# Moving the k mix, its square and a weight split forward inside the RWKV head-pair loop of a two-block kernel

### What does this kernel compute?

```python
def rwkv7_time_mix(z, mu, w0, w2, a0, a2, g2, k_k, k_a, r_k, gn_w, gn_b):
    zs = z + (jnp.pad(z, ((0, 0), (1, 0), (0, 0)))[:, :S] - z) * mu
    r, k, v, wd, ad, gd = _split(zs, (RW_DIM, RW_DIM, RW_DIM, DECAY_RANK, ICLR_RANK, GATE_RANK))
    w = -jax.nn.softplus(-(w0 + jnp.tanh(wd) @ w2)) - 0.5
    decay = jnp.exp(-jnp.exp(w.astype(jnp.float32)))
    iclr = jax.nn.sigmoid(a0 + ad @ a2)
    g = jax.nn.sigmoid(gd) @ g2
    kk = heads(k * k_k)
    kk = kk / jnp.maximum(jnp.sqrt(jnp.sum(kk * kk, axis=-1, keepdims=True)), 1e-12)
    k = k * (1.0 + (iclr - 1.0) * k_a)
    rh, kh, vh, ah = heads(r), heads(k), heads(v), heads(iclr)
    y = rwkv7_scan(rh, heads(decay), kh, vh, -kk, kk * ah)
    ...
```

### What does the change do?

For pair p+1, VectorE does the k mix and kkr right behind the decay scan (between levels 0 and 1) rather than between levels 1 and 2, and the r mix moves from behind level 2 to behind level 1. ScalarE computes the square of kkr ahead of the exponentials en and f behind level 1, rather than behind level 2. GpSimd no longer waits for the XT addition of level 0 ahead of its first weight split. The step tables follow the new order. `rwkv_prep_act` holds the square, `rwkv_exps_act` the exponentials, `rwkv_kk_dve` kkr.

```diff
--- before.py
+++ after.py
@@ -444,10 +444,10 @@
 GEMM = Steps("r", "k", "w", "a", "g", "v", first=("k", "r", "w", "a", "g", "v"))
 EV = Steps("r", "k", "w", "a", "g", "v", first=("k", "r", "w", "a", "g", "v"))
 MIX = Steps("dk", "k", "dr", "r", "dv", "v")
-PREP_V = Steps("c0", "c1", "c2", "c3", "cx", "kkr", "big", "rn", "kk", "b", "na", "nr", "kf", "ks", "rk",
+PREP_V = Steps("c0", "c1", "c2", "c3", "kkr", "cx", "big", "rn", "kk", "b", "na", "nr", "kf", "ks", "rk",
                first=("kkr", "c0", "c1", "c2", "c3", "cx", "big", "rn", "kk", "b", "kf", "ks", "na", "nr", "rk"))
 PREP_G = Steps("bt", "bh", "kt", "kh")
-PREP_A = Steps("en", "f", "sqk", "ep", "epx", "rt", first=("sqk", "rt", "en", "f", "ep", "epx"))
+PREP_A = Steps("sqk", "en", "f", "ep", "epx", "rt", first=("sqk", "rt", "en", "f", "ep", "epx"))
 SSQ_P = Steps("ssq", "rn")
 FRONT_P = Steps("trA", "trB", "trK", "trV", "T0", "T1", "T2", "T3")
 FRONT_A = Steps("trA", "trB", "trK", "trV")
@@ -1363,11 +1363,10 @@
 
         def between(l):
             if l == 1 and p + 1 < PAIRS:
+                rwkv_prep_act(act, s, b, p + 1)
                 rwkv_exps_act(act, s, b, p + 1, ("en", "f"))
             if l == 2:
                 rwkv_gv_act(act, s, b, p)
-                if p + 1 < PAIRS:
-                    rwkv_prep_act(act, s, b, p + 1)
                 if p:
                     rwkv_post_act(act, s, b, p - 1)
                 if p + 1 < PAIRS:
@@ -1428,15 +1427,15 @@
         def between(l):
             if p + 1 < PAIRS and l == 0:
                 rwkv_scan_dve(dve, s, b, p + 1)
+                rwkv_mix_dve(dve, s, b, p + 1, "k")
+                rwkv_kk_dve(dve, s, b, p + 1)
             if l == 1 and p:
                 rwkv_mean_dve(dve, s, b, p - 1)
             if p + 1 < PAIRS:
                 if l == 1:
                     rwkv_prep1_dve(dve, s, b, p + 1)
-                    rwkv_mix_dve(dve, s, b, p + 1, "k")
-                    rwkv_kk_dve(dve, s, b, p + 1)
+                    rwkv_mix_dve(dve, s, b, p + 1, "r")
                 if l == 2:
-                    rwkv_mix_dve(dve, s, b, p + 1, "r")
                     rwkv_mix_dve(dve, s, b, p + 1, "v")
                 if l == 3:
                     rwkv_rn_dve(dve, s, b, p + 1)
@@ -1466,8 +1465,6 @@
         def between(l):
             if l in (1, 3):
                 u = unit1(p + 2, "r" if l == 1 else "k")
-                if l == 1:
-                    pool.wait_ge(s["inv_v"], INV_V(p, "T01"))
                 low_parts(pool, s, b, u, u + 1, LOW_PIECES)
             if p + 1 < PAIRS and l == 5:
                 rwkv_prep_pool(pool, s, b, p + 1, "bk")
```

### What did one profiled run look like?

One profiled execution on the slowest core, in us unless ns is written; L12 is line 12 of the kernel. 1 busy time (PEld: TensorE's weight loads), 2 busy tenths in 40 slices (PEclk: granted clock), 3 DMA queues, 4 the chain that ended last, 5 costly groups with the idle time before them and its releaser, 6 DMA issues. The chain is left out here.

```text
span 3896.3 us, 72656 instructions
## 1 busy us (share of the span) xinstructions
PE 3740.2 (96%) x30904; PEld 3036.9 (78%) x30904; DVE 1828.9 (47%) x2868; ACT 1584.8 (41%) x2643; POOL 1782.5 (46%) x1132
## 2 busy tenths in 40 slices
PE   8999989999998999998999999899999999999998
PEld 6888768878886788866878887778878877787887
DVE  7778652265635878754226554453231134323112
ACT  5555252343334555534334334454332235433222
POOL 4656434434444556634434445453444436343443
PEclk9999999989998999999999999899999999999999
DMA  4111213335532211122324543212222221222222
GB/s 139 57 57 57 94 53 116 100 136 192 186 103 76 93 62 57 62 88 79 103 87 173 185 172 103 71 65 71 98 88 97 97 81 65 75 94 91 95 96 86
DMA packets 108753, 379.88 MB, mean 97 GB/s; under 512 B 12560, under 2 KB 12944, under 8 KB 107792
## 3 DMA queue, kind: packets, MB, share of 16 engines
q1 hardware_dynamic: 102816, 365.66, 27.5%
q10 hardware_dynamic: 5616, 9.58, 0.7%
HBM read 359.46 MB, written 15.73 MB: 96 GB/s over the span
## 5 line engine op out<-in xcount | busy, mean ns | idle before, releaser
L299 POOL TENSOR_TENSOR Wlo<-raw,Whi 128x1024 fp32r<-128x1024 f32 (+1 forms) x744 | 1389.6, 1881 | 1697.1 <-ACT Whi L284 1658.1
L232 PE MATMUL ps<-hh,Whi 128*128 128x512 f32 x2864 | 1147.0, 400 | 22.8 <-DVE hl L383 10.2
L232 PE MATMUL ps<-hl,Whi 128*128 128x512 f32 x2864 | 1122.2, 392 | 0.0
L232 PE MATMUL ps<-hh,Wlo 128*128 128x512 f32 x2864 | 1121.2, 391 | 0.0
L284 ACT ACTIVATE Whi<-raw 128x1024 fp32r<-128x1024 f32 x552 | 579.2, 1055 | 689.4 <-PE ps L232 613.8
L232 PEld LDWEIGHTS ps<-hh,Whi 128*128 128x128 f32 x2864 | 541.4, 189 | 148.0 <-issue 15.7
L232 PEld LDWEIGHTS ps<-hh,Wlo 128*128 128x128 f32 x2864 | 541.5, 189 | 115.4
L232 PEld LDWEIGHTS ps<-hl,Whi 128*128 128x128 f32 x2864 | 541.9, 189 | 107.9 <-issue 1.9
L232 PE MATMUL ps<-gh,Whi 128*128 128x512 f32 x864 | 337.6, 391 | 3.8 <-POOL Wlo L299 3.8
L232 PE MATMUL ps<-gl,Whi 128*128 128x512 f32 x864 | 336.2, 389 | 0.0
L232 PE MATMUL ps<-gh,Wlo 128*128 128x512 f32 x864 | 336.2, 389 | 0.0
(11 more groups left out here) (365 smaller groups left out, 5680.8 us busy)
## 6 DMA issues: line engine op xcount, KB each, us to landing
raw<-in_stream SPq DMA_DIRECT2D x554, 512.0 KB, 3.3
ada<-in_ada SPq DMA_DIRECT2D x96, 512.0 KB, 4.2
park_x<-xT SPq DMA_DIRECT2D x2, 2048.0 KB, 7.2
park_yh<-yh ACTq DMA_DIRECT2D x16, 256.0 KB, 2.1
park_yl<-yl ACTq DMA_DIRECT2D x16, 256.0 KB, 2.7
xT<-park_x SPq DMA_DIRECT2D x2, 2048.0 KB, 8.4
yrh<-park_yh SPq DMA_DIRECT2D x16, 256.0 KB, 4.7
yrl<-park_yl SPq DMA_DIRECT2D x16, 256.0 KB, 4.9
```

Of the source, the lines that this page charges most:

```text
L232: last = pe.matmul(ps, left[a](k), right[c](k), start=start and k == 0 and i == 0, stop=stop and k == n - 1 and i == 2)
L299: last = pool.tensor_tensor(b["Wlo"][:, slot, part], b["raw"][:, raw_slot(b, u), part], b["Whi"][:, slot, part].bitcast(F32), SUB)
```

### How long did it take before?

| | before |
|---|---|
| median of 3 runs | 3898.1 us (3896.1 to 3899.71) |
| profiled execution: its time, span in the trace | 3898.1 us, 3896.3 us |
| granted TensorE clock, mean | 0.979 |
| TensorE matmul busy | 3740.2 us (96%) |
| TensorE weight load busy | 3036.9 us (78%) |
| VectorE busy | 1828.9 us (47%) |
| ScalarE busy | 1584.8 us (41%) |
| GpSimd busy | 1782.5 us (46%) |

### Faster or slower?

Change in run time: +1.0%.

| | before | after |
|---|---|---|
| median | 3897.6 us (4 runs, 3896.1 to 3899.7) | 3938.4 us (4 runs, 3933.2 to 3941.8) |
| ratio | | 1.0104, 95% interval 1.009 to 1.0118 |
| span in the trace | 3896.3 us | 3931.4 us |

The kernel became slower by 40.7 us, or 1.04%. The profiled execution of after is the fastest of its four, so the two traces differ by 35.1 us only.

A forecast was written before the change was run, and what follows sets the result against it. The prediction took TensorE to bound the head-pair loop and added 0.1 us per pair for the delayed Wc copy: 3898.1 + 14 x 0.1 = 3899.5 us, range 3893 to 3908.

The forecast's parts named there:

- TensorE bounds the loop and nothing could be won there: Head-pair loop: TensorE busy 343.4 of 345 us, so the change can win at most the 1.6 us left idle.
- the level-1 updates of X are the last thing TensorE needs of VectorE at level 2: VectorE: level-1 updates (about 1.35 us) end near 277.5, just as TensorE reaches level 2; the filler GEMM covers that.
- the earlier weight split on GpSimd about evens out: GpSimd: Wlo pieces (3.33 us) start some 1.8 us sooner, beside the XT additions rather than the scan, about evening out.
- ScalarE's Wc copy is held up by 0 to 0.7 us a pair: ScalarE: f, behind kkr, square and table load, ends between 278.3 and 279.0; Wc copy started at 278.26; 0 to 10 us total.
- its unfavourable case: ScalarE: kkr always at 276.3 or later, every Wc copy 0.7 us late, 3908 us; slower by over 0.2% given 0.18.
- One wait only: Pair loop: only TensorE's wait for the Wc copy was priced, taken as 0.1 us per pair over 14 pairs.

### Why was the prediction wrong?

It forecast no change: 3899.5 us in a range of 3893 to 3908, and the kernel took 3938.4. The main cause is that VectorE finishes what level 2 of the inversion needs 2.3 us after TensorE, which has no slack in the pair loop, could start it. VectorE has the k mix and kkr (3.1 us) ahead of its level-1 updates and of the subtraction of the previous pair's mean (L1216), and its XT additions and scan take 1.7 us longer because GpSimd, which no longer waits, now works beside all of them. That is 4.8 us more, where 2.5 us were free: 1.16 us for which VectorE had sat idle ahead of the updates, and 1.3 us between the end of the mean and TensorE's start. The wait that shows is the one for the mean, the read that frees the PSUM bank of the product gv: 2.2 to 2.3 us in 12 of 16 pairs, 27.0 us in the trace. GpSimd's part alone fits into the free time and cost nothing (3896.7 us, ratio 1.0003). The new order on VectorE and ScalarE without it cost 0.27% (3906.2 us), and both together 1.04%. A second chain, on ScalarE, ends together with this wait (the copy Wc starts 0.73 us behind TensorE's first product of the level, before 0.72), so that moving the mean alone out of the way left the ratio at 1.0093.

- **That TensorE bounds the loop and nothing could be won there** was right. It was busy 343.4 of 345 us before. Neither the change nor any of its six variants came out faster than before.

- **That the level-1 updates of X are the last thing TensorE needs of VectorE at level 2** was the step that failed. The prediction put their end (277.5 us, 9.1 us behind the first XT addition) at the moment when TensorE gets there and called that covered by the projection matmuls that fill the gap between the levels. Their end it had right but for the second failed step below: with GpSimd's wait put back they ended at 9.08 us. But it stopped one instruction short. The mean stands right behind these updates, and its bank is claimed at level 2. Before, it ended 1.3 us ahead of TensorE (7.84 against 9.14 us behind the first XT addition), so no profile row named it as a wait. The k mix and kkr ahead of it take 3.1 us, of which the 1.16 us for which VectorE had sat idle before its updates were free. That is 0.6 us too much already: with GpSimd's wait put back the mean ended 0.54 us late. With the mean itself put ahead of the k mix, the wait for it vanished, though not the loss.

- **That the earlier weight split on GpSimd about evens out** was the second step that failed. The prediction let the Wlo pieces slow the XT additions in exchange for a faster scan. The additions went from 1.78 to 3.07 us. The scan did not get faster, but went from 2.86 to 3.28 us, because GpSimd's last Wlo piece and then its TM masks ran beside it, and they slow it as much: of its four parts three had taken about 0.89 us and one 0.43, and now all four take 0.85 to 0.89. Together 1.71 us a pair. With this wait alone put back the changed kernel took 3906.2 us (ratio 1.0027). Taken alone from the kernel before, it cost nothing. So the cost is not the contention but the contention on a path from which the other move had taken the slack. The prediction weighed the two parts apart, as if each had its own slack.

- **That ScalarE's Wc copy is held up by 0 to 0.7 us a pair** had the mechanism right and the size wrong. The square of kkr waits 3.98 us for kkr, and the table load and exponentials come only behind it. f ends 12.2 us behind the first XT addition, where the prediction had 9.9 to 10.6, since the 1.7 us above were missing. With GpSimd's wait put back f ended at 10.5 us, inside those bounds. That this kernel's 3906.2 us is close to the 3908 us which the prediction gave as its unfavourable case is partly luck: its trace names the mean for 6.6 us and Wc for 3.1 (2.0 of which the kernel before had too), two waits that end together, and the prediction had only the second.

- **One wait only** had a price in the prediction, that for Wc, where three are late here. With the square alone put back the ratio was 1.0094, with the mean alone put ahead 1.0093, and with both 1.0051. Either cure alone leaves TensorE idle for as long, and only the name of the wait changes. The first pair of each layer, which has no mean to wait for, lost 1.9 us in the changed kernel all the same, 0.7 to X and 1.2 to Wc. Below both lies a third wait, for X itself (11.4 us in 14 pairs), which all but goes (0.7 us) when GpSimd waits again: with all three put back or ahead the kernel took 3902.2 us (ratio 1.0014). The 5 us that are left stay open, and so does how the 0.27% without GpSimd's part divides between VectorE's order and ScalarE's.

The Trainium skill, "SBUF — State Buffer", section "Who interferes with whom", says that a VectorE instruction with two SBUF inputs contends with a GpSimd instruction that reads SBUF. The trace agrees: the XT additions, both of whose inputs are in SBUF, went from a median of 421 ns to 850 ns beside the Wlo pieces, while the X additions, which have one input in PSUM, kept 0.41 us beside them. By that rule the scan, which also has two SBUF inputs, stays slow beside either GpSimd operation, as it did.

The Trainium skill, "ScalarE: Activation LUTs", section "What ACT_TABLE_LOAD costs", gives 1283 ns for the load itself, which the traces show too (1.28 us). It also counts a drain of about 1380 ns to every switch. No such gap shows in these rows: the load starts 0.02 us behind the end of the square and en starts 0.01 us behind the load. The 2.0 us from load to f are from rows.

### What carries over to other kernels?

Before moving work forward on an engine that seems to have slack, list everything behind the insertion that the bounding engine waits for, up to its next two or three waits, with the releases of PSUM banks among them, and give each the margin that the timeline shows; an engine that is never named as a releaser may be 1.3 us from being one. Add all delays of one path before comparing them with its slack once. When one wait is cured and the time stays, look at which wait took its place before dropping the cause.

### What did the runs show of the hardware?

Each scan is four instructions of 128 columns. The durations of the four (ns: least, median, most), first in the start-up part of the kernel before, where GpSimd was idle; then in one pair of that kernel, beside the Wlo pieces; then in the same pair of the changed kernel, beside a Wlo piece and the TM masks:

```profile
L1048 DVE TENSOR_TENSOR_SCAN cum<-const,wS x4: 392/394/412, 61.4 to 62.3; 128x128 f32<-128x128 f32 x4
```

```profile
L1048 DVE TENSOR_TENSOR_SCAN cum<-const,wS x4: 425/888/896, 270.2 to 272.2; 128x128 f32<-128x128 f32 x4
```

```profile
L1048 DVE TENSOR_TENSOR_SCAN cum<-const,wS x4: 846/886/889, 280.2 to 282.5; 128x128 f32<-128x128 f32 x4
```

So one such instruction takes about 0.89 us beside either kind of GpSimd work and 0.39 alone. The whole scan took 1.36, 2.86 and 3.28 us. The 0.42 us between the last two is the one of four, the first, that had started ahead of the Wlo pieces before (270.21 against 270.26 us) and took 0.43 us. The XT additions doubled, from 421 to 850 ns. With GpSimd's wait alone taken away, VectorE was slowed in the same way and the ratio was 1.0003, since VectorE had the time to spare.
